# Sparse attention's front in a one-core transformer kernel: query norms as scale of the exponentials, compression in seven parts between tiles, compressed scores in a bank of their own

## The chip, the core and the metric

The program runs on one core of one Trainium2 chip, in one launch. The metric is the device time in microseconds (us), here the median of the runs of a program. Engines are named as the profile names them: PE is TensorE with its matmuls (PEld its weight loads), DVE VectorE, ACT ScalarE, POOL GpSimd, SP SyncE, whose queue issues the weight transfers.

## What is computed

The reference is a stack of eleven residual updates over 256 tokens (272 with 16 meta tokens in the second half), width 1024: a convolution module, sparse attention, gated linear attention, sliding window attention, each followed by a feed-forward block. The change concerns the sparse attention ("nsa") alone. Cut to what matters:

```python
q = partial_rope(rmsnorm(q, q_gain), positions)          # 16 heads of 64
k = partial_rope(rmsnorm(kv[:, 0], k_gain), positions)   # 3 kinds, 4 groups
v = kv[:, 1]
blocks = kv_c[:, :, :, blk_idx, :] + cmp_pos             # 15 blocks of 32 tokens, step 16
hid = gelu(einsum('cbgnf,cfe->cbgne', flat, cmp_w1) + cmp_b1)
comp = einsum('cbgne,cef->cbgnf', hid, cmp_w2)           # compressed keys and values
s_c = einsum(qc, k_cmp) * scale; p_c = masked_softmax(s_c, ...); o_c = p_c @ v_cmp
s_s = einsum(qc, k_s) * scale;   p_s = masked_softmax(s_s, ...); o_s = p_s @ v_s
s_w = einsum(qc, kw) * scale;    p_w = masked_softmax(s_w, ...); o_w = p_w @ v_w
o = g[0] * o_c + g[1] * o_s + g[2] * o_w                 # then o @ w_out
```

With 256 tokens all blocks of 64 are selected, so the second and third softmax are plain causal ones over two sets of keys.

## The kernel before

Weights stream from memory in tiles of 128x1024 through a ring of six slots. SP issues a transfer when the slot is free; ACT makes the high part of a tile (`split`, L1979), DVE the low part (L2119), five tiles ahead of PE (`ahead`). A product `gemm` is three matmuls for each of eight pieces (high by high, high by low, low by high, L1833), 24 instructions of 128x256 for a tile, into one PSUM bank. Each engine's work is written out by hand in its own order, and semaphores join them: `n_used` counts the small results that DVE has taken, `acc_used` the banks of tiles that it has emptied.

In the sparse attention, `nsa_pe` runs 12 key and value tiles, one gate tile and 8 query tiles (two heads each). Tiles take turns in the banks acc0 to acc3. Between tiles stand small products (`small`, `mean`): the rotation of a tile ("p", L648), its mean of squares per head as rows (L636, 16x256), and the factor of the norm spread back over the partitions ("r", L651). They take turns in three banks, mix1, mix2 and stat. DVE empties a tile (L925, L929, L945), applies the rotation (`rotated`, L904 to L909) and the factor (`scaled`, L914); ACT squares (L805) and takes roots (`rooted`, L812), DVE inverts them (`inverse`, L918). The keys' factors come between the query tiles, the queries' own factors after all of them.

After the last query tile PE does, in this order: rotation and mean of the last tile; the compression of keys and values, 128 matmuls of 64 rows by 128 columns of weights and 32 moving columns (L680), into acc0 and acc1; the bias of the positions (L685); the queries' factors ("r"), the fold of the two halves of the compression among them (L691); transposes of the gates (L698) and of the values (L706); the second compression product for keys (L712) and values (L715); the compressed scores, 16 matmuls in acc0 (L723). ACT evacuates, takes the gelu (L839, L843) and copies the turned values (L846, L847).

Attention then goes in 16 pairs of units (two heads against one set of keys). For a pair PE makes the scores (`scores`, L737), DVE adds the mask and finds the minimum (`least`, L1001), ACT takes the exponential with that minimum as bias and its sum (L859), DVE multiplies by gate over sum (`normal`, L1015 to L1020), PE turns the probabilities (`turned`, L752), ACT copies them (L873) and PE multiplies by the values (`values`, L774, L776). Queries carry a sign of -1, so that the maximum is a minimum. The compressed softmax is done once for all heads (L974 to L978, L850, `compressed`, L987 to L992) and its probabilities are turned along with the first four pairs (L756).

Of the kernel before, what the change touches and what calls it, by code (L numbers as in the profile page):

```python
# [32 lines left out]
P = 128  # L33
D = 1024
KD = D // P
# [104 lines left out]
def build(nc, a, out, upto):  # L140

    with ExitStack() as ctx:
# [358 lines left out]
        def area(n):  # L501
# [45 lines left out]
        n_late, n_ev, n_fold = sem("n_late"), sem("n_ev"), sem("n_fold")  # L547
        n_mask, n_tr, n_vt, n_gt, n_hid, n_pos, n_gelu, n_comp, n_kc, n_vc = (
            sem("n_" + s) for s in ("mask", "tr", "vt", "gt", "hid", "pos", "gelu", "comp", "kc", "vc"))
# [7 lines left out]
        for _i in range(6):  # L557
            SMALL += [("p", 6 + _i), ("r", _i)]
        SMALL += [("p", i) for i in (12, 13)] + [("r", i) for i in range(6, 14)]
# [66 lines left out]

        def nsa_pe(pe, gemm, begin, opening):
            pe.wait_ge(shape_ok, 11)

            def mean(m):  # L630

                g = m % 6 if m < 6 else m - 6
                pe.wait_ge(n_sq, m + 1)
                if m == 6:
                    pe.wait_ge(n_root, 1)
                nc.tensor.matmul(mix[0][0:16, 0:SEQ], nhead[:, 15 - 2 * g:31 - 2 * g], nsq[:, m % 8, :],  # L636
                                 start=(g == 0), stop=(m in (5, 13))).then_inc(n_mean, 1)

            def small(kind, m):
                n = SMALL.index((kind, m))  # L640
                if n >= 3:
                    pe.wait_ge(n_used, n - 2)
                dst = (mix[1], mix[2], stat)[n % 3][:, 0:SEQ]
                g = m if m < 6 else m - 6
                if kind == "p":
                    pe.wait_ge(n_a, m + 1)
                    v = nk[:, m, :] if m < 6 else nq[:, m - 6, :]
                    nc.tensor.matmul(dst, nrotg[:, m // 2 if m < 6 else 3, :], v, start=True, stop=True).then_inc(n_perm, 1)  # L648
                else:
                    pe.wait_ge(n_rec, 1 if m < 6 else 2)  # L650
                    nc.tensor.matmul(dst, nsel[g // 4][:, g % 4, :], nr[:, m // 6 if m < 12 else 1, :], start=True, stop=True).then_inc(n_bc, 1)  # L651

            begin(2, ("nsa_kv", 0), ("nsa_kv", 1))
            for t in range(2, 12):
# [4 lines left out]
                for m in KEY_AFTER.get(t, ()):  # L659
                    small("p", m)  # L660
                    mean(m)
            gemm("nsa_gate", xh, xl, META, None)
            for m in range(KD):
                gemm("nsa_q", xh, xl, META, None, first=m, last=m + 1)
                if m:
# [7 lines left out]

            pe.wait_ge(n_w, 32)
            pe.wait_ge(n_v, 2)
            for c in range(2):
                src = (nk, nv)[c]
                for l in range(16):
                    for h in range(2):
                        ins = nc.tensor.matmul(acc[h][:, 32 * c:32 * c + 32], nw1[DH * h:DH * h + DH, c, l].rearrange("p s e -> p (s e)"),  # L680
                                               src[DH * h:DH * h + DH, 0:2, l:SEQ:16], start=(l == 0), stop=(l == 15))
                        if c == 1 and l == 15:
                            ins.then_inc(n_hid, 1)
            for c in range(2):
                ins = nc.tensor.matmul(acc[2][0:DH, c:c + 1], npb[0:DH, DH * c:DH * c + DH], nunit[0:DH, :], start=True, stop=True)  # L685
            ins.then_inc(n_pos, 1)
            for m in range(6, 9):
                small("r", m)
            for h in range(2):
                pe.wait_ge(n_ev, 2 * h + 2)  # L690
                nc.tensor.matmul(acc[h][0:DH, 64:64 + 4 * NCMP], nfold, nev[:, h, :], start=True, stop=True).then_inc(n_fold, 1)  # L691
            for m in range(9, 14):
                small("r", m)

            pe.wait_ge(n_sig, 1)
            pe.wait_ge(n_used, len(SMALL))
            for qt in range(2):
                ins = nc.tensor.transpose(stat[:, P * qt:P * qt + P], tg[:, 1, META + P * qt:META + P * qt + P], ident[:])  # L698
            ins.then_inc(n_tr, 1)

            pe.wait_ge(n_v, 6)
            pe.wait_ge(n_gt, 1)
            for b in range(2):
                for kt in range(2):
                    for t in range(2):
                        ins = nc.tensor.transpose((stat, acc[3])[b][:, 256 * kt + P * t:256 * kt + P * t + P],  # L706
                                                  nv[:, 2 + 2 * b + t, P * kt:P * kt + P], ident[:])
                ins.then_inc(n_tr, 1)
            pe.wait_ge(n_gelu, 6)
            for h in range(2):  # L710
                for t in range(2):
# [1651 lines left out]
```

## Time and profile before

| | |
|---|---|
| median of 3 runs | 1815.43 us (1814.43 to 1819.96) |
| profiled execution, own time | 1822.71 us |
| its span in the profile | 1821.0 us |
| mean granted TensorE clock | 0.976 |
| busy, share of the span | PE 97%, PEld 92%, DVE 67%, ACT 50%, POOL 6% |
| chain that ended last | PE 86%, DVE 9%, ACT 2%, issue 2%, DMA 1% |
| sparse attention | key tiles from about 343 us, output product from 518.54 us |

Times of rows are counted from the span's start. The granted clock is a share of full speed, 1.00 for 2.4 GHz and 0.50 for 1.2 GHz. In the timeline a row gives start, duration, engine, line, operation, written and read tensors, shape and count; matmuls overlap, so that their spacing is read from starts, not from durations. A float32 matmul shows as two passes ("x2") of the array.

### The profile page before, as it was taken

Reading aid. Unit: us, or ns where it says so; the run is one execution under the profiler, and the core shown is the slowest. Engines: PE = TensorE matmul, PEld = TensorE weight load, DVE = VectorE, ACT = ScalarE, POOL = GpSimd, SP = SyncE. Lnnn points to the kernel's source line nnn. Section 1 sums busy time; section 2 is a strip of 40 time slices with the busy share of each in tenths; the row PEclk is TensorE's granted clock in tenths of the full one; section 3 lists DMA queues with packets and bytes.
Section 4 is the critical chain, followed back from the end, with each engine's and each line's share of the span. In section 5 each row is a group of like instructions: output and inputs, shape, how many; then the busy total and the mean of one; then the engine's idle time right before and its main releaser. Section 6 shows DMA issues by size and latency. Waiting matters only on the chain.

```text
span 1821.0 us, 33032 instructions
## 1 busy us (share of the span) xinstructions
PE 1773.7 (97%) x13528; PEld 1673.1 (92%) x13528; DVE 1224.9 (67%) x2058; ACT 916.1 (50%) x1608; POOL 111.7 (6%) x149
## 2 busy tenths in 40 slices
PE   7999999999899999999999999999999998999998
PEld 6999998888579998999999789999999997699998
DVE  7977786774777666766556367665577657767664
ACT  7656455442765455444445445444554545555452
POOL 2001320200010001000000010000000010000000
PEclk9999999996899999999999899999999998999999
DMA  5205655541025566555544134555365563145553
GB/s 172 85 32 186 232 185 198 186 146 40 1 93 188 185 194 200 177 175 176 190 139 140 62 124 140 173 174 186 128 198 183 185 207 106 47 138 192 186 194 126
DMA packets 76470, 276.36 MB, mean 152 GB/s; under 512 B 8672, under 2 KB 9824, under 8 KB 76192
## 3 DMA queue, kind: packets, MB, share of 16 engines
q1 hardware_dynamic: 75168, 270.57, 45.1%
q0 software_dynamic: 288, 2.30, 0.4%
q8 instruction: 108, 1.77, 0.4%
q10 hardware_dynamic: 864, 1.38, 0.2%
q14 instruction: 42, 0.34, 0.1%
HBM read 273.16 MB, written 1.05 MB: 151 GB/s over the span
## 4 chain that ended last, share of the span: by engine, by line
PE 86%; DVE 9%; ACT 2%; issue 2%; DMA 1%; ACTq 0%; DVEq 0%
PE acc L1833 42%; PE mix L1833 18%; PE acc L1829 5%; PE acc L1830 3%; DVE scr L405 3%; DVE wl L2119 2%; PE acc L1853 2%; DMA arrived<-in_w 1%; PE mix L1934 1%; PE stat L1884 1%; PE mix L1853 1%; PE mix L1925 1%; PE mix L774 1%; PE acc L1925 1%; ACT wh L1979 1%
## 5 line engine op out<-in xcount | busy, mean ns | idle before, releaser
L2119 DVE TENSOR_TENSOR wl<-arrived,wh 128x1024 fp32r<-128x1024 f32 x514 | 636.3, 1238 | 395.8 <-ACT wh L1979 382.5
L1979 ACT ACTIVATE wh<-arrived 128x1024 fp32r<-128x1024 f32 x514 | 542.1, 1058 | 594.9 <-DMA arrived<-in_w 594.2
L1833 PE MATMUL acc<-xh,wh 128*128 128x256 f32 (+1 forms) x1504 | 430.1, 286 | 0.1
L1833 PE MATMUL acc<-xh,wl 128*128 128x256 f32 (+1 forms) x1504 | 427.7, 284 | 0.0
L1833 PE MATMUL acc<-xl,wh 128*128 128x256 f32 (+1 forms) x1504 | 427.3, 284 | 0.0
L1833 PE MATMUL acc<-hx,wh 128*128 128x256 f32 (+1 forms) x1664 | 302.9, 283 | 0.0
L1833 PEld LDWEIGHTS acc<-xh,wh 128*128 128x128 f32 x1504 | 285.0, 189 | 6.3 <-issue 5.2
L1833 PEld LDWEIGHTS acc<-xh,wl 128*128 128x128 f32 x1504 | 285.2, 190 | 0.0
L1833 PEld LDWEIGHTS acc<-xl,wh 128*128 128x128 f32 x1504 | 284.0, 189 | 0.2
L1833 PE MATMUL mix<-xh,wh 128*128 128x256 f32 (+1 forms) x960 | 276.6, 288 | 1.0 <-DVE wl L2119 0.9
L1833 PE MATMUL mix<-xh,wl 128*128 128x256 f32 (+1 forms) x960 | 275.0, 286 | 0.0
L1833 PE MATMUL mix<-xl,wh 128*128 128x256 f32 (+1 forms) x960 | 274.8, 286 | 0.0
L1833 PEld LDWEIGHTS acc<-hx,wh 128*128 128x128 f32 x1664 | 257.7, 188 | 0.4 <-issue 0.4
L1833 PE MATMUL acc<-hx,wl 128*128 128x256 f32 (+1 forms) x832 | 236.0, 284 | 0.0
L1833 PEld LDWEIGHTS mix<-xh,wh 128*128 128x128 f32 x960 | 183.6, 191 | 4.1 <-issue 2.5
L1833 PEld LDWEIGHTS mix<-xh,wl 128*128 128x128 f32 x960 | 183.8, 191 | 0.0
L1833 PEld LDWEIGHTS mix<-xl,wh 128*128 128x128 f32 x960 | 183.1, 191 | 0.2
L1833 PEld LDWEIGHTS acc<-hx,wl 128*128 128x128 f32 x832 | 156.3, 188 | 0.0
L1829 PE MATMUL acc<-hx,wh 128*128 128x512 f32 x416 | 146.3, 396 | 0.9 <-DVE hx L894 0.9
L1830 PE MATMUL acc<-hx,wl 128*128 128x256 f32 x416 | 116.6, 280 | 0.0
L1829 PEld LDWEIGHTS acc<-hx,wh 128*128 128x128 f32 x416 | 78.1, 188 | 19.5 <-DVE hx L894 1.2
L1795 POOL TENSOR_TENSOR sumsq<-sq 128x256 f32<-128x256 f32 (+1 forms) x11 | 11.9, 1082 | 1297.6 <-ACT sq L2062 882.1
(450 smaller groups left out, 2257.2 us busy)
## 6 DMA issues: line engine op xcount, KB each, us to landing
arrived<-in_w SPq DMA_DIRECT2D x514, 512.0 KB, 3.4
scr<-in_cmp_w POOLq DMA_DIRECT2D x1, 2048.0 KB, 9.3
x<-in_x ACTq DMA_DIRECT2D x4, 272.0 KB, 7.0
out<-x SPq DMA_DIRECT2D x8, 128.0 KB, 1.8
par<-in_par ACTq DMA_DIRECT2D x1, 235.0 KB, 7.3
scr<-in_positions POOLq DMA_DIRECT2D x1, 128.0 KB, 6.4
scr<-in_cmp_w POOLq DMA_DIRECT2D x1, 32.0 KB, 10.0
scr<-in_w_gate POOLq DMA_DIRECT2D x1, 32.0 KB, 2.0
```

The costliest lines, as they stand in the source:

```text
L405: nc.vector.scalar_tensor_tensor(cw[:, j % 2, n % 2, :], cu[:, j, n:n + SEQ], col("conv_w", CONV * j + n), cw[:, j % 2, n % 2, :], ALU.mul ...
L774: nc.tensor.matmul(dst[:, 0:SEQ], nvt[:, b, DH * g:DH * g + DH], nPT[:, n % 4, 0:SEQ], start=(b == 0 and j < 2), stop=False)
L1795: step(pool.tensor_tensor(sumsq[:, c:], sq[:, 0, c:], sq[:, 1, c:], ALU.add))
L1829: nc.tensor.matmul(bank(name, t)[:, 0:2 * SEQ], wh[:, h.slot, w], hx[:, :, k, META:], start=(k == 0), stop=False)
L1830: ins = nc.tensor.matmul(bank(name, t)[:, 0:SEQ], wl[:, h.slot, w], hh[:, k, META:], start=False, stop=(k == kt - 1))
L1833: ins = nc.tensor.matmul(bank(name, t)[:, 0:L - c], w_part[:, h.slot, w], v_part[:, k, c:], start=(k == 0 and w_part is wh and v_part is h ...
L1853: nc.tensor.matmul(bank(name, t)[:, 0:L - c], w_part[:, slot, k * P:(k + 1) * P], hi[:, k, c:], start=(k == 0 and w_part is wh), stop=False)
L1884: ins = nc.tensor.matmul(stat[:, 0:L - c], ones[:], sq[:, k, c:], start=(k == 0), stop=(k == KD - 1))
L1925: ins = nc.tensor.matmul(bank(name, t)[:, 0:L - c], w_part[:, slot, w], v_part[:, k, c:], start=(k == 0 and w_part is wh and v_part is xh) ...
L1934: nc.tensor.matmul(mix[0][:, 0:P], ones[:], ident[:], start=True, stop=True)
L1979: nc.scalar.activation(wh[:, h.slot, :], raw(h.slot), ACT.Copy).then_inc(w_hi, 1)
L2119: nc.vector.tensor_tensor(wl[:, h.slot, :], raw(h.slot), wh[:, h.slot, :].bitcast(F32), ALU.subtract).then_inc(w_lo, 1)
```

## The change

It does six things, all in the sparse attention.

- Query factors are no longer multiplied into the queries. The mean of squares of a query tile is taken with tokens on partitions (two products of 128 columns of weights and 2 moving columns, into mix0 as 128x32), its root and reciprocal are columns, and the factor goes into the exponential's scale (`nqm`), into the minima (one more small multiplication for a pair of units) and into the centred compressed scores (one more multiplication each).
- Keys' factors are asked for one query tile earlier: the first stands behind query tile 0.
- The compression is done in seven parts: values behind key tiles 4, 7, 8 and 11, keys behind query tiles 2, 3 and 4, in banks of their own, acc3 and stat. Its evacuation, fold, gelus and second products follow behind query tiles 4, 5 and 6, and so do the turned gates, the bias and the turned values, which DVE now copies.
- So key and gate tiles take turns in three banks, query tiles in two, and the small products in two, mix1 and mix2.
- The compressed scores have acc2 to themselves: six of eight query tiles are done right behind the last tile, two behind the first pair's scores. Queries are released tile by tile (`n_q`).
- DVE takes the minima by pairs of units, in another order at the start, and the split of one weight tile moves from beside the last query tile to ahead of the second normalisation. ACT copies the compressed values, which DVE did.

The core of the diff:

```diff
+            if name in ("nsa_kv", "nsa_gate"):
+                return acc[t % 3]
+            if name == "nsa_q":
+                return acc[(t + 1) % 2]
...
+        VALUE_PARTS = {4: (0, 4), 7: (4, 8), 8: (8, 12), 11: (12, 16)}
+        KEY_PARTS = {2: (0, 5), 3: (5, 10), 4: (10, 16)}
+        nqroot, nqr, nqm = (sumsq[:, 32 * n:32 * n + 32] for n in range(3))
+        hidden = (acc[3], stat)
...
+                    for qt in range(2):
+                        c = 16 * qt + 2 * (m - 6)
+                        ins = nc.tensor.matmul(mix[0][:, c:c + 2], nsq[:, m % 8, P * qt:P * qt + P], nhead[:, 15:17], start=True, stop=True)
+                    ins.then_inc(n_mean, 1)
...
+            def compress(c, first, end):
+                src = (nk, nv)[c]
+                for l in range(first, end):
+                    for h in range(2):
+                        ins = nc.tensor.matmul(hidden[h][:, 32 * c:32 * c + 32], nw1[DH * h:DH * h + DH, c, l].rearrange("p s e -> p (s e)"),
+                                               src[DH * h:DH * h + DH, 0:2, l:SEQ:16], start=(l == 0), stop=(l == 15))
...
                 if m:
                     small("p", 5 + m)
                     mean(5 + m)
-                if 0 < m < 7:
-                    small("r", m - 1)
+                if m < 6:
+                    small("r", m)
+                if m in KEY_PARTS:
+                    pe.wait_ge(n_used, SMALL.index(("r", 1)) + 1)
+                    compress(0, *KEY_PARTS[m])
...
+            pe.wait_ge(n_kc, 2)
+            compressed_scores(0, 6)
             pe.wait_ge(acc_used, TILE["nsa_q"] + 8)
             small("p", 13)
             mean(13)
...
+            pe.wait_ge(n_used, len(SMALL))
             scores(0)
+            compressed_scores(6, KD)
             scores(1)
             scores(2)
...
-                    nc.scalar.activation(nP[:, n % 4, s], nS[:, n % 4, s], ACT.Exp, scale=-1.0, bias=nstat[:, at_:at_ + 1],
+                    nc.scalar.activation(nP[:, n % 4, s], nS[:, n % 4, s], ACT.Exp, scale=nqm[:, r:r + 1], bias=nstat[:, at_:at_ + 1],
                                          accum_out=nstat[:, 48 + at_:49 + at_]).then_inc(n_exp, 1)
...
             exps(0)
             exps(1)
+            values_out()
+            compressed_exps()
...
+                    step(nc.vector.reciprocal(nqr, nqroot))
+                    step(nc.vector.tensor_scalar(nqm, nqr, -1.0, None, ALU.mult))
...
             least(0)
+            centred(0)
+            centred(1)
+            compressed(0)
+            normal(0)
             least(1)
-            compressed(0)
             compressed(1)
             least(2)
-            least(3)
-            for p in range(PAIRS):
+            ahead(BASE["nsa_q"] + 7)
+            for p in range(1, PAIRS):
                 normal(p)
```

Three places show how the instructions move. The first is PE between query tiles 0 and 1, then 1 and 2. Before, tile 1 (acc2) is the first with anything behind it: rotation, mean, first key factor.

```order
L1833 MATMUL acc2<-xh,wl 128x256
L648 MATMUL mix1<-sq,ts 128x256 [waits n_a,n_used]
L636 MATMUL mix0<-scr 16x256 [waits n_root,n_sq]
L651 MATMUL mix2<-y,tu 128x256 [waits n_rec,n_used]
L1833 MATMUL acc3<-xh,wh 128x256 [waits acc_used,w_lo]
```

With the change the factor (L668) stands behind tile 0 (acc1), ahead of tile 1 (acc0).

```order
L1921 MATMUL acc1<-xh,wh 128x256
L1921 MATMUL acc1<-xl,wh 128x256
L1921 MATMUL acc1<-xh,wl 128x256
L668 MATMUL mix1<-y,tu 128x256 [waits n_rec,n_used]
L1921 MATMUL acc0<-xh,wh 128x256 [waits acc_used,w_lo]
```

What moved is the wait for `n_rec`, the reciprocal of the keys' means, by one tile.

The second is PE behind the last query tile. Before, what stands between the compression (its last row is the first here) and the compressed scores (L723):

```order
L680 MATMUL acc1<-y,scr 128x32
L685 MATMUL acc2<-scr 64x1 x2
L651 MATMUL stat<-y,tu 128x256 [waits n_rec,n_used]
L691 MATMUL acc0<-scr 64x60 [waits n_ev]
L698 MATMUL stat<-ident,tg 128x128 [waits n_used,n_sig]
L706 MATMUL stat<-ident,y 128x128 [waits n_gt,n_v]
L712 MATMUL acc2<-scr 64x16 [waits n_gelu]
L715 MATMUL mix0<-scr 128x64 x4
L723 MATMUL acc0<-scr,sq 128x32 [waits n_kc]
```

Now, from the last query tile's rotation (L665) and mean (L654) to the second pair's scores:

```order
L665 MATMUL mix1<-sq,ts 128x256 [waits n_a,n_used]
L654 MATMUL mix0<-scr 128x2 [waits n_sq]
L746 MATMUL acc2<-scr,sq 128x32 [waits n_q,n_kc]
L746 MATMUL acc2<-scr,sq 128x32 [waits n_q]
L665 MATMUL mix2<-sq,ts 128x256 [waits n_a,n_used,acc_used]
L768 MATMUL acc1<-scr,sq 128x128 [waits n_q,n_used]
L768 MATMUL acc0<-scr,sq 128x128 [waits n_q]
L768 MATMUL mix2<-scr,sq 128x128 [waits n_q,n_csub]
```

Compression, factors, transposes and second products are gone from here; the compressed scores come ahead of the last rotation.

The third is DVE at the start of attention. Before, centring (L974 to L978) is ahead of the first minima (L1001), and the first normalisation (L1015) behind four units' minima and both compressed softmaxes (L987):

```order
L974 TENSOR_TENSOR scr<-acc0,scr 128x256 [waits n_cs]
L978 TENSOR_TENSOR scr<-scr 128x256 [waits dve_step]
L1001 ISA y,scr<-acc1,scr 128x128 [waits n_s,n_tr,n_mask]
L987 TENSOR_REDUCE scr<-scr 128x16 [waits n_cexp,n_late]
L1001 ISA y,scr<-mix2,scr 128x128 [waits n_s]
L1015 RECIPROCAL scr<-scr 128x4 [waits n_exp]
```

Now the reciprocal of the query factors (L978 of the changed kernel), minima (L1083), their factor (L1089), centring with its factor (L1052, L1058), one compressed softmax (L1067), the normalisation (L1101), and the moved split (L2207):

```order
L978 RECIPROCAL sumsq<-sumsq 128x32 [waits n_root,n_q]
L1083 ISA y,scr<-acc1,scr 128x128 [waits n_tr,n_s,n_mask,dve_step]
L1089 TENSOR_TENSOR scr<-scr,sumsq 128x4 [waits dve_step]
L1052 TENSOR_TENSOR scr<-acc2,scr 128x256 [waits n_cs]
L1058 TENSOR_TENSOR scr<-scr,sumsq 128x256 [waits dve_step]
L1067 TENSOR_REDUCE scr<-scr 128x16 [waits n_cexp,n_late]
L1101 RECIPROCAL scr<-scr 128x4 [waits n_exp]
L1083 ISA y,scr<-mix2,scr 128x128 [waits n_s]
L2207 TENSOR_TENSOR wl<-arrived,wh 128x1024 [waits w_hi]
```

The first normalisation moved ahead of the second pair's minima; the split came in behind the third pair's.

## Rows read from the trace of the kernel before

**Rows 1.** Chain of waits, query tiles: start, us, engine, tensor written, line, count.

```profile
398.26 0.43 PE stat L648 x2
398.70 0.54 PE mix L636 x2
399.23 0.62 PE mix L651 x2
...
418.25 3.01 PE acc L1833 x24
```

**Rows 2.** Timeline of PE, first rows of each half of the compression.

```profile
423.32 3.77 PE L680 MATMUL acc<-scr 64*128 64x32 f32 x64
...
426.92 6.31 PE L680 MATMUL acc<-y,scr 64*128 64x32 f32 x64
```

**Rows 3.** Windows: stretch, length, busy (x) of PE, PEld, DVE, ACT, POOL, clock, DMA.

```profile
427.00:428.00 1.00, 1.00 (x20) 1.00 (x18) 0.36 (x1) 0.00 (x0) 0.00 (x0) 0.86 0.00 0
```

**Rows 4.** Chain of waits, from the compression's end to the compressed scores.

```profile
433.22 0.51 PE acc L685 x4
...
436.59 0.61 PE acc L691 x4
...
442.37 0.68 PE stat L698 x2
443.47 1.09 PE stat L706 x4
444.55 0.85 PE acc L706 x4
445.41 0.55 PE acc L712 x8
445.96 1.91 PE mix L715 x8
448.35 7.05 PE acc L723 x32
```

**Rows 5.** Timeline of DVE: a weight split, first centring, second pair's normalisation.

```profile
421.87 1.23 DVE L2119 TENSOR_TENSOR wl<-arrived,wh 128x1024 fp32r<-128x1024 f32 x1
...
455.42 0.43 DVE L974 TENSOR_TENSOR scr<-acc,scr 128x256 f32<-128x256 f32 x1 [5.44 <-PE acc L723]
455.88 0.42 DVE L977 TENSOR_REDUCE scr<-scr 128x16 f32<-128x256 f32 x1
...
466.10 0.17 DVE L1015 RECIPROCAL scr<-scr 128x4 f32<-128x4 f32 x1
```

**Rows 6.** Timeline of PE, first transposes of the second pair.

```profile
469.98 0.55 PE L752 MATMUL acc<-ident,scr 128*128 128x128 f32 x3
```

**Rows 7.** Timeline behind the gate tile: gate out, table load, root, reciprocal.

```profile
387.62 0.42 DVE L937 TENSOR_TENSOR tg<-acc,rx 128x256 f32<-128x256 f32 x1 [0.97 <-PE acc L1833]
...
389.47 1.28 ACT L812 ACT_TABLE_LOAD   x1
...
390.76 0.47 ACT L812 ACTIVATE ry<-mix,eps 16x256 f32<-16x256 f32 x1
...
391.26 1.74 DVE L918 RECIPROCAL y<-ry 16x256 f32<-16x256 f32 x1 [0.55 <-ACT ry L812]
```

**Rows 8.** Windows around an idle PE in the gated linear attention.

```profile
1000.00:1004.60 4.60, 2.09 (x20) 1.68 (x19) 4.45 (x9) 2.02 (x3) 0.00 (x0) 1.00 0.37 122
1004.60:1008.00 3.40, 3.40 (x19) 3.07 (x18) 0.48 (x3) 2.59 (x6) 0.00 (x0) 0.50 0.00 0
```

**Rows 9.** Groups of ACT by form: count, busy us, mean ns, idle before.

```profile
L859 ACT ACTIVATE scr<-y,scr 128x256 f32<-128x256 f32 x32 | 16.3, 509 | 0.0
...
L358 ACT ACTIVATE scr<-scr,par 128x256 f32<-128x256 f32 x8 | 4.7, 588 | 0.5 <-DVE scr L423 0.5
```

**Rows 10.** Timeline of ACT, copies that begin two rounds of the loop.

```profile
492.45 0.49 ACT L873 ACTIVATE scr<-acc 128x384 f32<-128x384 f32 x1 [0.28 <-PE acc L752]
...
495.61 0.49 ACT L873 ACTIVATE scr<-acc 128x384 f32<-128x384 f32 x1 [0.55 <-PE acc L752]
```

More of the change, by code:

```diff
@@ L667, in nsa_pe, with compressed_scores @@
                     mean(5 + m)
-                if 0 < m < 7:
-                    small("r", m - 1)
+                if m < 6:
+                    small("r", m)
+                if m in KEY_PARTS:
+                    pe.wait_ge(n_used, SMALL.index(("r", 1)) + 1)
+                    compress(0, *KEY_PARTS[m])
+                if m == 1:
+                    small("gates", 0)
+                elif m == 3:
+                    small("place", 0)
+                elif m in (5, 6):
+                    small("values", m - 5)
+            def compressed_scores(first, end):
+                for j in range(first, end):
+                    pe.wait_ge(n_q, j + 1)
+                    for qt in range(2):
+                        c = 256 * qt + 32 * j
+                        ins = nc.tensor.matmul(acc[2][:, c:c + 32], nq[:, j, P * qt:P * qt + P], nkc[:, j // 4].rearrange("p h n -> p (h n)"),
+                                               start=True, stop=True)
+                if end == KD:
+                    ins.then_inc(n_cs, 1)
+            pe.wait_ge(n_kc, 2)
+            compressed_scores(0, 6)
             pe.wait_ge(acc_used, TILE["nsa_q"] + 8)
@@ L672, in nsa_pe @@
             mean(13)
[L674 to L708, printed above, removed]
@@ L845, in nsa_act, with values_out @@
-            act.wait_ge(n_tr, 3)
-            nc.scalar.activation(nvt[:, 0, :], stat[:, :], ACT.Copy).then_inc(n_vt, 1)
-            nc.scalar.activation(nvt[:, 1, :], acc[3][:, :], ACT.Copy).then_inc(n_vt, 1)
-            for h in range(2):
-                act.wait_ge(n_csub, h + 1)
-                nc.scalar.activation(ncs[:, h], ncs[:, h], ACT.Exp, scale=-1.0).then_inc(n_cexp, 1)
+            nc.scalar.activation(root[:, 0:1], eps[:, 0:1], ACT.Exp)
+            def values_out():
+                act.wait_ge(n_comp, 1)
+                for r in range(4):
+                    nc.scalar.activation(nvc[:, :, r, :], hidden[1][:, 256:512].rearrange("p (g d) -> p g d", g=4), ACT.Copy,
+                                         scale=rowmask[:, r:r + 1]).then_inc(n_vc, 1)
@@ L852, in exps, with compressed_exps @@
+            def compressed_exps():
+                for h in range(2):
+                    act.wait_ge(n_csub, h + 1)
+                    nc.scalar.activation(ncs[:, h], ncs[:, h], ACT.Exp, scale=-1.0).then_inc(n_cexp, 1)
             def exps(n):
@@ L954, in nsa_dve @@
+                if m:
+                    rotated(5 + m, 1)
+                if m < 6:
+                    scaled(m)
+                if m == 1:
+                    gates()
+                elif m == 3:
+                    place()
+                elif m in (5, 6):
+                    values_turned(m - 5)
             rotated(13)
             inverse(1)
-            dve.wait_ge(n_pos, 1)
-            nc.vector.tensor_tensor(nbias[0:DH, :], acc[2][0:DH, 0:2], par[0:DH, COL["cmp_b1"]:COL["cmp_b1"] + 2], ALU.add).then_inc(n_pos, 1)
```

247 lines of the change are left out of this document (149 added, 98 removed).

## The prediction

> **What bounds the kernel now.** I read the page first: TensorE (PE) is busy nearly all of the span and carries the chain that ended last, so whatever the change adds to PE between dense tiles counts in full. Then I read the granted clock by windows, to find where the sparse attention runs PE at half speed, the chain of waits over the same stretch, and the timeline of VectorE (DVE) and ScalarE (ACT) for what is late next. The reader is to see three stretches.
>
> 1. The query tiles. A tile is 3.01 us of dense matmuls plus 0.43 for its rotation, 0.54 for its mean of squares and 0.62 for one factor spread over the partitions, in a row on PE with nothing between [rows 1].
> 2. The front proper. After the last query tile (its matmuls end at 418.25 + 3.01 = 421.26; I call this T) come 128 narrow compression matmuls. The first 64 passes take 426.92 - 423.32 = 3.60 us, 56 ns each, at full clock [rows 2]; then the granted clock falls from 2.4 to 1.2 GHz within the window 427 to 428 [rows 3], and everything up to the first units of attention is paid at half speed: 0.22 us a pass in the compressed scores (7.05 over 32) [rows 4].
> 3. The attention loop, from 466.10, where DVE takes up the second pair of units (its normalisation) [rows 5], and 469.98 = T + 48.7, where PE turns that pair [rows 6].
>
> So T + 48.7 is the mark to measure against. The front is a chain of small steps at half clock; most of it needs no result of the last query tile.
>
> **The change, part by part.** First what is put between the dense tiles, all at full clock.
> - Compression in seven parts: 128 passes at 56 ns [rows 2], 7.2 us.
> - Bias, fold, transposes of the gates, of the values (two groups), and the two products with the second weights: 0.51 + 0.61 + 0.68 + 1.09 + 0.85 + 0.55 + 1.91 = 6.20 us at half clock [rows 4], so 3.1 us at full.
> - The mean of a query tile becomes two products with 128 columns of weights and 2 moving columns. No row has that shape; it is between 0.22 us (four passes like the compression's 56 ns) and 0.44 us (four like the compressed scores' 0.22 at half clock, 0.11 at full). I take 0.44, whose weights are as large. Against 0.54 that saves 0.1 on six tiles: -0.6.
> - Six factors for keys stay; eight for queries go, and were all in stretch 2.
> - The key and gate tiles use three banks, query tiles two. The third key tile finds its bank not yet emptied behind DVE's first reciprocal of the layer: 0.3 us once, my estimate, at most 1. For query tiles DVE empties a bank well within one tile, so nothing. Small results go through two banks instead of three; each waits for the one two before it, which DVE has taken by then. I cost that at nothing; if DVE fell one operation behind, it would be 0.4 us a tile (0.43, [rows 5]).
>
> **A new wait.** The first key factor is asked for after query tile 0 instead of tile 1. It needs the root and the reciprocal that begin only when the gate tile is out: DVE at 387.62, table load 389.47, root 390.76, reciprocal 391.26 + 1.74 = 393.00 [rows 7]. Tile 0 ends about 3 us after 387.5, at 390.5. PE stands for 2.5 us, and the tiles behind it with it. What does that do to the clock? In the row of 1000 to 1004.6, PE is busy 2.09 of 4.60 us, idle 2.5, and the stretch after it runs at 0.50 [rows 8], the 1.2 GHz level. I take one such stretch of 3.4 us: half of it, 1.7, is lost.
>
> Sum up to T': 7.2 + 3.1 - 0.6 + 0.3 + 2.5 + 1.7 = **14.2 us later** than T.
>
> **After T'.** Counted from T' (a DVE operation over 128x256 starts 0.46 after the one before, a small one about 0.2 [rows 5]):
> - DVE empties the tile, makes one product of rotation and copies the compressed keys twice: +1.4. PE can start the compressed scores then: 24 of the 32 passes at 0.11, +4.0; rotation and mean of the last tile, +5.0.
> - DVE's three rotation steps, +6.0; reciprocal and negation of the query factors (128x32 now), +6.5. The 1.74 us reciprocal over 16x256 [rows 7] and all eight spreads leave the chain.
> - Then DVE does, in another order, the same set that it did from 455.42 to 466.10 [rows 5], 10.7 us with few waits: two centrings, two compressed softmaxes, three pairs of minima, one normalisation. Added: two multiplications (0.46 each), three small ones with a step (0.25 each), the split of a weight tile that is moved here from beside the last query tile (1.23, [rows 5]), and a wait of some 0.6, since ACT first copies the compressed values and only then takes the compressed exponentials. +20.6 for the second normalisation, which was at T + 44.8.
> - PE cannot turn the second pair before +22. Its own way is longer, since it has stood mostly idle from +7 and works at half clock: first pair, ACT's copies, values, scores. +24.0, and 0.5 more until the clock is back. **+24.5, where it was +48.7: 24.2 us won.**
>
> ACT's table loads grow by one (the exponential's, behind the last root) and another pair moves between query tiles 5 and 6. A switch is seen as 1.28 us, and the function starts at once behind it: load at 389.47, root at 390.76 [rows 7]. The four extra microseconds on ACT in tile 5 lie beside a PE tile of over 5 us: nothing. The Trainium skill ("ScalarE: Activation LUTs", What ACT_TABLE_LOAD costs) counts about 1380 ns of drain on top of each load. By that the last load would end 0.2 us behind the first minima and ACT's block in tile 5 would reach some 2 us into tile 6; the total would be about 0.8 us later. The rows show no drain, so I leave it out.
>
> No DMA moves; the sequencer's order and POOL's are unchanged, POOL only clears its buffer earlier. The moved split is awaited by the output product's fifth tile, 50 us later.
>
> **The loop.** The scale of the exponential becomes a column instead of a constant. An activation with one column as operand takes 509 ns at 128x256, one with two 588 [rows 9]; so 0.08 x 4 = 0.32 us a pair on ACT. ACT comes round every 3.16 us (492.45 to 495.61) and is idle 0.28 and 0.55 of it [rows 10]: covered in one pair, just short in the other, 0.04 us in six pairs. DVE adds 0.25 a pair to about 2.8. I take +0.5 in all; uncovered it would be 15 x 0.32 = 4.8.
>
> **Sum.** 14.2 - 24.2 + 0.5 = -9.5 us. The profiled execution took 1822.7 us, so it would take 1813.2; it stands 7.3 above the median of the runs, 1815.4, from which the same difference gives **1805.9 us**.
>
> **Rivals.**
> *The stall costs no clock, and the tail keeps its own.* For: the tiles around the stall are dense, and the price of the tail holds about 1 us of work at half clock that might still run at full; against: the row of 1004.6 [rows 8]. 1.7 + 1.0 less: 1803.
> *The loop pays.* ACT and DVE are near its period and wait for each other in turn. For: idle of only 0.28 us; against: PE, not ACT, sets the 3.16. +4.8: 1810.5.
> *Clock falls between tiles (the slow side).* With narrow matmuls, transposes and 2-column products in each gap, PE's dense share in a tile drops from 3.0 of 4.6 us to 3.0 of some 5.5, and the clock fell 4.4 us after dense work ended at 423.3 [rows 2, 3]. The Trainium skill ("TensorE: Matmul & The Clock Gate", A second HAM failure mode: psum-queue depth-cycling) tells of a kernel that idled briefly between groups through cycling banks and lost its full clock again and again; in this trace the query tiles with small work in three banks stayed at full clock. Each stretch at 0.50 loses 1.7 us; three more give 1811. From six more the gain is gone, and with nine of the some twenty in the key and query stretch the time is 1821. This decides if the seven parts look idle to the chip, as the 64x32 stream did.
> *The change does not do what it says.* The compressed work leaves the front, yet the second pair waits as long, because DVE's and ACT's steps behind the last tile (T + 6.5 to + 22) do not shrink as reckoned: say 6 us longer, 1812.
>
> **How the numbers follow.** A difference under 0.3% (5.4 us) can hardly be told from none here. Forecast 0.50, no clock loss 0.17, loop 0.12, clock between tiles 0.13 (half of it slow), not as it says 0.08. Faster: 0.48 + 0.17 + 0.05 + 0.03 + 0.03 = 0.76; slower 0.07; within 0.3%: 0.17. The forecast's own bounds are +-4 (mean 0.22 to 0.44, bank wait 0 to 1, tail +-2.5). Range 1799 to 1813, with the first three rivals' middles in it.
>
> **What would show it.** Right: a PE gap of 2.5 us at the first factor and a half-clock stretch behind it; compression passes of 56 ns between tiles; last query tile 14 us later; second pair turned 24 to 25 us behind it; loop period 3.16 to 3.2. Wrong: several stretches at 0.50 between 355 and 435 us, a period above 3.3, or DVE waiting for compressed scores or exponentials by more than 2 us.

## The result and the profile after

| | before | after the change |
|---|---|---|
| median, timed side by side | 1817.45 us (20 runs, 1810.23 to 1824.55) | 1813.22 us (20 runs, 1808.05 to 1822.05) |
| ratio of the two | | 0.9972, 95% interval 0.9959 to 0.9985 |
| profiled execution, own time | 1822.71 us | 1811.26 us |
| its span, mean granted clock | 1821.0 us, 0.976 | 1809.1 us, 0.985 |
| last query tile's matmuls end (T), from the first mean matmul of this layer | +72.9 | +89.8 |
| second pair of units turned, from T | +48.7 | +23.8 |
| from there to the output product (the loop) | 48.6 us | 51.1 us |
| output product begins | +170.2 | +164.7 |

The change is faster by 0.28% (about 5 us; the interval is 2.7 to 7.5), where 9.5 us was forecast. The prediction held that less than 0.3% can hardly be told from none and gave it a chance of 0.17; with twenty runs of each, the interval lies clear of 1. The lower four rows are positions in the one profiled execution of each, counted from the mean-of-squares matmul that stands ahead of the key tiles (348.36 us before, 348.76 after): front and loop together give 16.9 - 24.9 + 2.5 = -5.4 us there, which is what the timed runs show. The profiled executions lie further apart (11.4 us) than the medians; where the rest is, a later part says.

The chain of waits of the changed kernel, query tiles to the first units (start, us, engine, tensor written, line, count; the fields are those of [rows 1]):

```profile
393.06 0.43 DVE tg L1013
...
394.90 1.28 ACT L843
396.20 0.47 ACT ry L843
396.69 1.75 DVE y L976
398.58 0.67 PE mix L668 x2
399.25 4.56 PE acc L1921 x24
403.81 0.43 PE mix L665 x2
404.24 0.34 PE mix L654 x4
404.58 0.62 PE mix L668 x2
...
408.41 0.43 PE mix L665 x2
408.84 0.34 PE mix L654 x4
409.18 0.62 PE mix L668 x2
411.05 3.04 PE acc L1921 x24
...
420.85 0.62 PE mix L668 x2
422.94 4.55 PE acc L1921 x24
...
435.72 2.86 PE acc L1921 x24
```

Five things are to be seen. The gate tile's root and reciprocal are the same steps as in [rows 7], but now PE stands behind them at 398.58. The dense tile behind that, 24 matmuls, takes 4.56 us instead of 3.0. The mean of a query tile is 0.34 us (0.54 in [rows 1]). Between 409.80, where the factor ends, and 411.05 stand the 20 passes of a key part (a product is two passes: the whole compression is 64 products and 128 passes, where the text ahead of the result counts 128 matmuls; its price goes by passes and is not touched). And a second dense tile, at 422.94, takes 4.55. The windows around both, and on through the loop (columns as in [rows 3]):

```profile
399.50:403.00 3.50, 3.50 (x19) 3.50 (x18) 0.92 (x2) 0.69 (x1) 0.00 (x0) 0.51 0.00 0
403.00:408.00 5.00, 5.00 (x39) 4.60 (x38) 3.39 (x7) 1.34 (x2) 0.00 (x0) 1.00 0.31 105
408.00:423.50 15.50, 15.50 (x149) 14.14 (x148) 9.68 (x19) 3.99 (x9) 0.46 (x1) 1.00 0.31 103
423.50:427.00 3.50, 3.50 (x19) 3.50 (x19) 0.06 (x1) 1.44 (x3) 0.50 (x1) 0.52 0.02 5
427.00:444.00 17.00, 16.05 (x131) 14.90 (x129) 9.55 (x20) 7.50 (x15) 0.00 (x0) 1.00 0.28 93
444.00:461.00 17.00, 11.06 (x54) 8.06 (x55) 14.93 (x58) 9.72 (x32) 0.00 (x0) 0.50 0.00 0
461.00:478.00 17.00, 14.51 (x116) 9.20 (x114) 13.65 (x67) 15.15 (x55) 0.00 (x0) 1.00 0.01 1
478.00:481.50 3.50, 3.50 (x18) 2.16 (x18) 2.45 (x12) 1.39 (x5) 0.00 (x0) 0.51 0.00 0
```

The clock column is 1.00 (2.4 GHz) but for four stretches at 0.50 (1.2 GHz): two lie on dense query tiles, with PE busy all through, one is the tail behind T (17 us, where the kernel before had 41), and one, at 478, is inside the loop, where there was none.

ACT grouped by form over 440 to 520 us, then the second group in the kernel before, then ACT's timeline where the loop lost most (idle before a row in brackets). [rows 9] has the first group's 509 ns of before:

```profile
L907 ACT ACTIVATE scr<-y,scr,sumsq 128x256 f32<-128x256 f32 x32 | 19.1, 598 | 0.0
L907 ACT ACTIVATE scr<-y,scr,sumsq 128x128 f32<-128x128 f32 x32 | 15.8, 495 | 6.5 <-DVE scr L1089 6.5
...
L885 ACT ACT_TABLE_LOAD x1 | 1.3, 1283 | 0.0
```

```profile
L859 ACT ACTIVATE scr<-y,scr 128x128 f32<-128x128 f32 x32 | 13.0, 406 | 2.9 <-DVE scr L1001 2.7
```

```profile
474.15 0.49 ACT L923 ACTIVATE scr<-acc 128x384 f32<-128x384 f32 x1 [0.89 <-PE acc L783]
...
479.96 0.49 ACT L923 ACTIVATE scr<-acc 128x384 f32<-128x384 f32 x1 [2.30 <-PE acc L783]
```

The second column as operand costs each exponential 0.09 us. In the middle of the loop pairs still come every 3.16 us; but from the turn of the fifth pair to that of the sixth it takes 5.46 (4.40 before), to the next 3.93 (3.16), and the last two, which have no scores beside them, 3.13 and 2.86 (2.78 and 2.49). Pairs are counted from one here; two of the expectations below count them from nought. The 5.81 us between the two copies above are that place. The chain of waits there, from the exponentials to the sixth pair's turn, in the kernel before and in the changed one:

```profile
478.76 1.74 ACT scr L859 x8
...
483.46 0.65 PE mix L765 x4
...
485.62 0.49 PE acc L752 x3
```

```profile
471.17 2.10 ACT scr L907 x8
...
476.50 0.65 PE mix L796 x4
...
479.09 0.83 PE acc L783 x3
```

From the start of the exponentials to PE's next product it is 4.70 us before and 5.33 now: 0.36 more on ACT, and 0.27 more on DVE behind it, for the small multiplication of the minima. From that product to the turn it is 2.16 and 2.59, with the half-clock stretch of 478 in it.

### The profile page after: what moved, and what is told of

Same layout as the page of the kernel before. It is cut to its first block, busy times and chain, and to the rows that moved or that the text cites. A ratio compares the mean times of both kernels' runs of the same rounds, so it can differ in the third digit from the quotient of the medians.

```text
span 1809.1 us, 33069 instructions
## 1 busy us (share of the span) xinstructions
PE 1754.9 (97%) x13528; PEld 1662.0 (92%) x13528; DVE 1221.0 (67%) x2067; ACT 923.6 (51%) x1613; POOL 113.8 (6%) x149
## 4 chain that ended last, share of the span: by engine, by line
PE 85%; DVE 9%; ACT 3%; DMA 2%; issue 1%; ACTq 0%; DVEq 0%
PE acc L1921 43%; PE mix L1921 19%; PE acc L1917 5%; PE acc L1918 3%; DVE scr L409 3%; PE acc L1941 2%; DVE wl L2207 2%; DMA arrived<-in_w 1%; PE mix L2022 1%; PE stat L1972 1%; PE mix L1941 1%; ACT scr L907 1%; PE mix L2013 1%; PE acc L1963 1%; ACT wh L2067 1%
## 5 line engine op out<-in xcount | busy, mean ns | idle before, releaser
L2207 DVE TENSOR_TENSOR wl<-arrived,wh 128x1024 fp32r<-128x1024 f32 x514 | 633.6, 1233 | 396.3 <-ACT wh L2067 383.0
L1883 POOL TENSOR_TENSOR sumsq<-sq 128x256 f32<-128x256 f32 (+1 forms) x11 | 11.7, 1060 | 1296.9 <-ACT sq L2150 875.5
```

The lines of the kernel that those rows point to most:

```text
L2207: nc.vector.tensor_tensor(wl[:, h.slot, :], raw(h.slot), wh[:, h.slot, :].bitcast(F32), ALU.subtract).then_inc(w_lo, 1)
```

## The experiments

Ten runs were made: the two kernels of the result once more, seven others, one of these twice. Each was timed or profiled beside the kernel before. In the table, T and the pairs are counted as above; "stretches" are those at half clock that begin between the query tiles; "ratio" is to the kernel before, with its 95% interval. Where only one execution was made there is no ratio.

| kernel | ratio | T | stretches | T to 2nd pair | loop |
|---|---|---|---|---|---|
| before, again | | 72.9 | none | 48.5 | 48.6 |
| the change | 0.9972 (0.9959-0.9985) | 89.8 | 2 | 23.8 | 51.1 |
| the change, again | 0.9968 (0.9953-0.9984) | 91.0 | 2 (one of 6.8 us) | 25.4 | 51.5 |
| factors later | 0.9950 (0.9931-0.9970) | 86.3 | 1 | 23.3 | 49.9 |
| few key products | | 83.4 | none | 25.4 | 51.4 |
| factor in the minima | 0.9954 (0.9934-0.9974) | 89.7 | 2 | 22.9 | 48.8 |
| minima, column of -1 | 0.9981 (0.9959-1.0002) | 89.8 | 2 | 23.6 | 51.1 |
| both edits | 0.9948 (0.9927-0.9968) | 89.4 | 3 | 22.9 | 48.8 |
| both edits, again | | 86.3 | 1 | 24.9 | 48.8 |
| key parts in one gap | 0.9948 (0.9928-0.9968) | 87.7 | 1 (6.8 us) | 23.4 | 48.8 |
| narrow work inside tiles | 0.9928 (0.9915-0.9942) | 85.7 | none | 24.9 | 48.8 |

**The two unchanged kernels again.** The changed one had

> The changed kernel once more, unchanged, for what differs from one execution to the next. If the clock falls between query tiles are caused by what stands there, a half-clock stretch (0.50) comes again behind the first key factor and again in the gap of query tiles 4 and 5, the last query tile ends 89 to 90 us behind the layer's mean of squares (89.80 in the first profile, 72.90 in the kernel before), and the output product begins at 164 to 166 (164.74 and 170.18). If they are chance, one or both are missing or elsewhere, and the two marks move by 1.6 us for each.

Measured: ratio 0.9968, T at 91.0, output product at 167.9, later than both marks of the expectation. The stretch at the stall began inside it this time and was 6.8 us long, and the one further on came a tile earlier:

```profile
396.50:403.50 7.00, 5.97 (x24) 5.35 (x25) 2.71 (x4) 1.53 (x3) 0.00 (x0) 0.54 0.12 49
417.00:421.00 4.00, 4.00 (x23) 3.98 (x23) 0.80 (x3) 1.06 (x1) 0.00 (x0) 0.57 0.01 2
```

So the same program loses clock between its tiles at places that differ from one execution to the next. The kernel before had

> The kernel before, unchanged, for how far one profiled execution stands from another. The front and the loop should repeat: last query tile at +72.9, second pair turned 48.7 us behind it, loop 48.6 us, within 1 us. If the difference of 7 us behind the attention is the clock's chance falls (theory), the stretches at half clock after 900 us differ from the first profile in number and length; rival: they are set by the kernel and repeat, 6.8 + 3.4 + 6.8 + 6.8 us again.

T, tail and loop repeated within 0.2 us. The rival was right on the later stretches, as far as two profiles show: 6.8 + 3.4 + 6.8 + 6.8 us at half clock between 950 and 1030 us, as in the first.

**Key factors a tile later.** Two factors behind query tile 1, then one a tile; the gates' transposes move ahead:

```diff
+        FACTORS = {1: (0, 1), 2: (2,), 3: (3,), 4: (4,), 5: (5,)}
...
-                if m < 6:
-                    small("r", m)
+                for r in FACTORS.get(m, ()):
+                    small("r", r)
```

> The first key factor goes back behind query tile 1 (two factors there), the turned gates take its place behind tile 0. Theory: PE no longer stands for the reciprocal (2.6 us) and keeps full clock behind it (1.6 us): last query tile ends 4.2 us earlier, output product begins 4.2 us earlier, ratio to the kernel before lower by 0.0023 than the changed kernel's. Rival A: the stall goes but the clock falls elsewhere in the query tiles: 2.6 us. Rival B: the front's end is set by DVE and ACT and PE's gain is taken back there: under 1 us.

T came to 86.3, 3.5 earlier: the 2.72 us stall is gone, two waits of 0.44 and 0.21 us on DVE took part of its place, and one stretch instead of two stood between the tiles. That is the stall (2.0 us net) and one stretch (1.5). The ratio fell by 0.0018 beside the change run again, with overlapping intervals.

**Few key products.** Of the sixteen steps of the key compression only the first and the last are computed; the values' are all there.

```diff
                 for l in range(first, end):
+                    if c == 0 and l not in (0, 15):
+                        continue
```

> Leaves out 14 of 16 steps of the key compression (28 of 32 matmuls; compressed keys are not the reference's). Theory: the second half-clock stretch, between query tiles 4 and 5, comes from the narrow key products in the gaps; without them the gaps of tiles 2, 3 and 4 shrink by 0.5, 0.5 and 0.6 us for their 8, 10 and 10 matmuls at 56 ns, and no stretch at 0.50 lies between query tile 2 and the last: last query tile 3.2 us earlier. Rival: transposes and 2-column products do it, or it follows the first fall: the stretch stays, 1.6 us earlier in all.

The stall was there in full, yet no half-clock stretch stood between the tiles at all:

```profile
385.00:433.50 48.50, 45.14 (x361) 41.72 (x360) 31.46 (x57) 21.79 (x35) 0.96 (x1) 1.00 0.36 118
433.50:454.00 20.50, 14.56 (x72) 11.96 (x71) 13.79 (x56) 8.74 (x27) 0.00 (x0) 0.51 0.02 6
```

T was 83.4: 3.1 less of clock and 3.3 less of passes (twice what was expected, as each of the 28 matmuls left out is two passes). With one profile this shows that the stall does not cost clock every time; it doesn't show that the key products caused the loss behind it.

**The query factor taken in the minima.** DVE's minimum already takes a scale, so it can be the factor's column; the exponential gets its constant back and DVE's small multiplication goes.

```diff
-                    nc.scalar.activation(nP[:, n % 4, s], nS[:, n % 4, s], ACT.Exp, scale=nqm[:, r:r + 1], bias=nstat[:, at_:at_ + 1],
+                    nc.scalar.activation(nP[:, n % 4, s], nS[:, n % 4, s], ACT.Exp, scale=-1.0, bias=nstat[:, at_:at_ + 1],
...
-                        ins = nc.vector.tensor_tensor_reduce(nS[:, n % 4, s], score_bank(n)[:, s], nmask[:, s], 1.0, 3e38, ALU.add,
+                        ins = nc.vector.tensor_tensor_reduce(nS[:, n % 4, s], score_bank(n)[:, s], nmask[:, s], nqr[:, r:r + 1], 3e38, ALU.add,
...
-                nc.vector.tensor_tensor(v, v, factor, ALU.mult).then_inc(n_min, 2)
+                ins.then_inc(n_min, 2)
```

> The query factor goes into the scale operand of DVE's masked minimum (a column), the exponential keeps the constant scale -1, and the small multiplication with its step behind each pair's minima falls away. Theory: the loop's 2.5 us of loss are ACT's second column operand (0.08 to 0.1 us on each of 64 exponentials) where ACT is not covered by PE, plus DVE's small step: pair 1 turned to output product goes from 51.1 back to 48.6 to 49.5 us; output product 1.5 to 2.5 us earlier, exponentials at 509 ns. Rival: the column slows DVE's minima by as much as it saves (0.1 us on each of 64), and the loop stays above 50.5.

The loop went to 48.8 us, the step from the fifth pair to the sixth to 4.64, and the stretch at half clock inside the loop was gone. ACT and DVE by form, over 440 to 520 us, in this kernel:

```profile
L907 ACT ACTIVATE scr<-y,scr 128x256 f32<-128x256 f32 x32 | 16.3, 508 | 0.0
```

```profile
L1084 DVE CUSTOM_DVE_ANT_0 y<-acc,scr,sumsq 128x256 f32<-128x256 f32 x24 | 11.5, 479 | 0.0
```

The column is not free on DVE either (479 ns, and 420 for the same minima in the changed kernel). In the steady pairs and the last two DVE has room for it; in the step to the sixth pair it hasn't, and the 4.64 there are 0.24 more than the 4.40 of before.

**Minima with the factor, exponentials with a column of -1.** This gives ACT its second column back and leaves DVE as in the kernel above; the diff is against that kernel.

```diff
                     step(nc.vector.reciprocal(nqr, nqroot))
+                    step(nc.vector.tensor_scalar(nqm, nqr, 0.0, -1.0, ALU.mult, ALU.add))
...
-                    nc.scalar.activation(nP[:, n % 4, s], nS[:, n % 4, s], ACT.Exp, scale=-1.0, bias=nstat[:, at_:at_ + 1],
+                    nc.scalar.activation(nP[:, n % 4, s], nS[:, n % 4, s], ACT.Exp, scale=nqm[:, r:r + 1], bias=nstat[:, at_:at_ + 1],
```

> The query factor in the minima, as before in that run, but ScalarE's exponentials again take their scale from a column (which holds -1), so ScalarE has the 0.08 us each and VectorE has neither the small multiplication nor the step ahead of it. If ScalarE's second column is what the loop pays for: loop 50.5 to 51.5 us as in the changed kernel, last two pairs 3.13 and 2.86, the pair behind the fourth 5.4 or more. If VectorE's extra step is: loop 48.8, last two pairs 2.78 and 2.49. If both have to be there: between, about 49.5.

Loop 51.1, fifth pair to sixth 5.53, last two 3.13 and 2.87, and a half-clock stretch at 474.8 inside the loop again. Beside the kernel above only ACT's column differs, and 2.3 of the 2.5 us are back: 1.1 are the exponentials', the rest is the half-clock stretch. That stretch came in four of the five profiles with the column (not with later factors) and in none of the seven without it, so it goes with the column, though not every time. The rows show this; the timed intervals of the two kernels overlap. The run does not show that DVE's small multiplication is free, since slower minima stand in its place: from the normalisation behind the exponentials to the outputs' low part (`hx`) DVE takes 2.82 us in the changed kernel, 2.79 in this one and in the one above, and 2.55 in the kernel before. So DVE's part is 0.2 to 0.3 us either way, at that one pair.

**Both edits,** the later factors and the factor in the minima, run twice:

> The key factors asked for a tile later and the query factor taken in the minima, together. If the two losses are independent (the theory), they add: last query tile at about +86.3 as in the run with later factors alone (the changed kernel: +89.8 to +91.0), second pair turned 23 us behind it, loop about 48.8 us, output product at about +158 from the first mean, and a median 4 to 6 us below the changed kernel's (about 1807, some 10 us below the kernel before). Rival: they recover the same microseconds, since both are in the end a matter of when the clock falls; then the median is that of either edit alone, about 0.995 of before, not 0.993.

> The kernel with both edits, unchanged, one more profile. If whether a gap of 2.6 to 2.9 us is followed by half clock differs from one execution to the next (theory), the half-clock stretches between query tiles differ from the first profile's three in number or place, each worth 1.5 us of T, and T + 1.54 per stretch fits 84.7. If the program fixes it, they repeat: behind gaps 1, 2 and 4, T at +89.4.

Loop and tail did as each edit did alone. T did not: 89.4 in the first profile, with three stretches, and 86.3 in the second, with one. Less 1.54 us a stretch, both are 84.7. The windows of the first profile, and of the second:

```profile
399.80:403.50 3.70, 3.70 (x21) 3.70 (x21) 2.02 (x5) 1.06 (x1) 0.00 (x0) 0.60 0.00 0
403.50:407.00 3.50, 3.50 (x35) 3.05 (x34) 2.38 (x4) 0.42 (x1) 0.00 (x0) 0.94 0.42 147
407.00:410.50 3.50, 3.50 (x20) 3.50 (x19) 0.85 (x2) 1.06 (x1) 0.00 (x0) 0.55 0.02 7
...
420.60:424.00 3.40, 3.40 (x19) 3.40 (x19) 0.44 (x2) 1.81 (x5) 0.92 (x1) 0.56 0.02 5
```

```profile
385.00:412.80 27.80, 27.15 (x234) 25.02 (x235) 18.40 (x31) 11.26 (x14) 0.00 (x0) 1.00 0.41 133
412.80:416.30 3.50, 3.50 (x19) 3.50 (x19) 0.37 (x2) 1.06 (x1) 0.00 (x0) 0.52 0.01 2
416.30:436.50 20.20, 19.57 (x168) 18.11 (x168) 12.58 (x25) 9.55 (x20) 0.96 (x1) 1.00 0.31 99
```

The timed ratio, 0.9948, is no clear sum of the two edits' (0.9950 and 0.9954; from the change's 0.9968 in that group they would add up to 0.9936); its interval holds both that and the ratio of either alone.

**Key parts in one gap** (on both edits):

```diff
-        KEY_PARTS = {2: (0, 5), 3: (5, 10), 4: (10, 16)}
+        KEY_PARTS = {4: (0, 16)}
```

> As the run with both edits, but the 64 key products of the compression stand in one gap (behind query tile 4) instead of three. Theory that it is the narrow work in every gap that lets the clock fall between tiles: gaps behind tiles 2 and 3 return to about 1.5 us, the gap behind tile 4 grows to some 4.5 to 5 us; the half-clock stretch between query tiles 3 and 5 then comes right behind that one gap, and T stays at about +86. Rival that a stretch of 3.6 us of narrow passes is too short to matter and that three short ones matter by their sum: no stretch at half clock between tiles, T at +84.7. If only the number of narrow passes before a point counts, the stretch stays where it is, at 415.

The gaps behind tiles 2 and 3 went to 1.3 and 1.65 us, and no stretch began there. The one behind tile 4 fell to half clock in its midst and took 6.96 us:

```profile
385.00:416.00 31.00, 30.35 (x248) 27.60 (x246) 21.38 (x36) 12.62 (x16) 0.00 (x0) 1.00 0.39 136
416.00:423.00 7.00, 7.00 (x60) 6.94 (x59) 0.92 (x3) 1.91 (x5) 0.96 (x1) 0.52 0.01 5
```

The clock followed the long gap, as the first theory said, though it fell inside it and lasted two stretches; T was 87.7 and not 86.

**Narrow work inside the tiles** (on both edits). The same matmuls, but the key products, the second factor and the transposes of gates and values are issued after the third, fourth or sixth of a dense tile's eight blocks:

```diff
+            BETWEEN["nsa_q", 1, 3] = lambda: small("gates", 0)
+            BETWEEN["nsa_q", 2, 3] = lambda: small("r", 1)
+            BETWEEN["nsa_q", 3, 2] = lambda: keys(0, 4)
+            BETWEEN["nsa_q", 3, 5] = lambda: keys(4, 8)
+            BETWEEN["nsa_q", 4, 2] = lambda: keys(8, 12)
+            BETWEEN["nsa_q", 4, 5] = lambda: keys(12, 16)
+            BETWEEN["nsa_q", 6, 3] = lambda: small("values", 0)
+            BETWEEN["nsa_q", 7, 3] = lambda: small("values", 1)
```

> As the run with both edits, with the same work on TensorE, but the key products of the compression, the second key factor and the transposes of gates and values are issued in the middle of dense query tiles (behind their third, fourth or sixth block) instead of all between two tiles, so that the gaps between tiles return to some 1.5 us behind tiles 2 to 4, 1.5 to 2.1 behind tile 1, and some 2.0 to 2.4 behind tiles 5 and 6. Theory that the clock falls behind a stretch of 2.5 us and more without dense work: no half-clock stretch between the query tiles, T at +84 to +85 (the run with both edits had three stretches and +89.4), second pair turned 23 us behind T, loop 48.8, median 2 to 4 us below that run's 1806. Rival that the share of narrow work over several tiles decides, wherever it stands: one to three stretches stay and T is 86 to 90, the median the same.

No stretch at half clock from the first key tile to the tail:

```profile
352.00:385.00 33.00, 32.87 (x265) 28.08 (x264) 22.09 (x36) 12.70 (x16) 0.00 (x0) 1.00 0.40 129
385.00:436.50 51.50, 50.43 (x420) 45.77 (x420) 31.82 (x58) 21.77 (x35) 0.96 (x1) 1.00 0.34 113
```

T was 85.7, 1.0 above the 84.7 that both edits would have with no stretch: a tile that is broken in two takes 1.62 + 1.62 = 3.24 us of dense matmuls instead of 3.0, one broken twice 1.26 + 1.26 + 0.91 = 3.43. The two tiles broken by the values' transposes took 3.00 and 2.95, so that it is less than that for the six tiles together. Even so its median is 1805.4 us beside 1818.0 of the kernel before. That no stretch fell rests on one profile. The interval of its ratio lies wholly below that of the change, so this version beats both kernels; against the one with both edits it is unresolved.

**The gaps counted.** In the profiles of all these kernels but the last, take each gap between the dense matmuls of two neighbouring query tiles, and look whether half clock began in it or on the tile behind it:

| gap | profiled gaps | with a half-clock stretch |
|---|---|---|
| up to 2.0 us | 28 | 0 |
| 2.3 us | 9 | 0 |
| 2.5 to 3.0 us | 34 | 9 |
| 3.3 us and more (the stall, or all key parts) | 6 | 5 |

It is a count of what stood ahead of a fall in this kernel, not a limit: 25 gaps of the third row had no fall behind them. The Trainium skill ("TensorE: Matmul & The Clock Gate", A second HAM failure mode: psum-queue depth-cycling) tells of a kernel whose brief pauses between groups lose the clock again and again; here the stall is one pause of 2.72 us and no such row of them, and the gap of 2.89 us in the changed kernel had no pause in it, only narrow matmuls, and it too stood ahead of a fall in the second profile.

## Why the prediction was off

The forecast was -9.5 us, 1805.9; measured were about -5 and 1813.2. Two of the 7.3 us are the base: the kernel before had a median of 1815.4 in its three runs and 1817.4 in the twenty beside the change. The other 5 are the difference itself. In the profiles the front's sum came out 2.7 us above the forecast, the loop 2.0 above and the tail 0.7 below, 4.0 together; the rest lies inside the timed interval. Two terms were mis-sized.

**The front's sum, T' = T + 14.2, was 16.9 (18.1 in the second profile).** This step failed, and the clock was half of it.
- Half-clock stretches between tiles: one was counted, 1.7 us. The first stands where it was expected, behind the stall; its cost is 4.56 - 3.03, 1.5, and not half the stretch, since dense matmuls start every 0.21 us there (twelve of them from 400.31 to 402.66) and every 0.12 at full clock. The second, on the tile at 422.94, was not in the forecast but in the rival "clock falls between tiles", as three or more. Together 3.1, so +1.4.
- Compression, 128 passes at 56 ns: the three key parts take 1.25, 1.24 and 1.47 us and the four value parts some 1.0 each, 8.0 in all instead of 7.2. The 56 ns came from 64 passes in one row and lack the joins of seven short series.
- Bias, fold, transposes and second products: 3.5 instead of 3.1, by the same chain. Means: 0.34 us instead of the 0.44 taken, inside its bounds; -1.2 instead of -0.6.
- The stall: PE idle 2.72 us, where 2.5 was worked out. Right in place, cause and size.
- The third key tile's wait for its bank: 0.13 us, where 0.3 was taken.
- These come to 16.2; 0.7 us was not traced to a row.

**The loop, +0.5, was +2.5.** The mechanism was named and priced (0.08 us an exponential; 0.09 measured), and the middle pairs stay at 3.16 as forecast. The term failed in size because it was worked out for the steady pairs alone. Where the split of the first outputs stands in the chain (fifth pair to sixth) or the scores are missing (last two), ACT's exponentials are on the path and nothing hides them. At the first place it is +1.1 (0.36 ACT's, 0.27 DVE's, 0.43 the clock's), at the step behind it +0.8 (the clock's), at the last two +0.35 and +0.37 (ACT's). The half-clock stretch lies over the first two. It is missing in the kernels without ACT's second column (48.8 us), and also with later factors, where the loop takes 49.9 with the column in place. So of the 2.5, 1.1 us is ACT's column, 0.2 to 0.3 DVE's multiplication, and some 1.2 the clock's (1.5 in the second profile). The prediction's own sign for the loop, a period of 3.16 to 3.2, held all the while. So the rival "the loop pays" was about half true, at 2.5 of its 4.8. The Trainium skill ("ScalarE: Activation LUTs", What ACT_TABLE_LOAD costs) gives about 93 ns for each operand that is a column; the groups by form agree, 598 - 509 = 89 and 495 - 406 = 89.

**The tail, T' + 24.5, was 23.8** in the first profile, 25.4 in the second, and 22.9 to 25.4 over all. As a sum it was right within its bounds, and in part by luck: compressed scores began at +1.4 as forecast and the query factors were ready at +7.1 (+6.5), but the second normalisation began only at +21.9 (+20.6), and PE's turn of that pair came 1.9 us behind it and not 3.9. How long half clock lasts behind T goes with it in all ten profiles of kernels with the changed front: 22.9 to 23.3 where it is 10.2 us, 23.4 to 23.8 where it is 17.1, 24.9 to 25.4 where it is 20.5. The table load behind the last root took 1.28 us and the function began 0.02 us later (444.03 + 1.28, then 445.33), so leaving the drain out of the sum was right too. Order on SP and POOL cost nothing visible.

With all three terms as the profiles give them the sum is 16.9 - 24.9 + 2.5 = -5.4.

**Why the profiled executions differ by 11.4 and not 5.4.** Between the start of the output product and the end, code that the change does not touch took 1302.4 us before and 1295.6 after; the layer itself began 0.4 us later in the changed kernel's profile, so that the spans differ by 11.9. All twelve profiles fall in line with the time at half clock between 940 and 1040 us:

| half clock there | profiles | output product to end |
|---|---|---|
| 23.8 us | before twice, few key products | 1302.4 to 1302.5 |
| 10.2 us | the change again, factors later, both edits again, inside tiles | 1296.9 to 1297.1 |
| 6.8 us | the change, factor in minima, column of -1, both edits | 1295.4 to 1295.6 |
| 3.4 us | key parts in one gap | 1293.3 |

The one kernel with 23.8 us that has the changed front shows that it is no property of the old front. The medians don't hold the 6.9 us: they differ by about as much as front and loop do. That the moment at which the later work arrives decides it is argued from this table, and wasn't tested by itself. For the forecast it was right to take a difference and put it on the median, and not on the profiled time.

## What to carry over

Work that is moved between dense matmuls to fill a front should be put in pieces that keep each gap short, or inside the tiles: inside them eight breaks cost 1.0 us together, and half clock stood behind 14 of the 40 gaps of 2.5 us and more, at 1.5 us each and more. A column in place of a constant is paid on the engine that takes it: put it where the chain of the loop's irregular pairs has room, since the steady pairs hide it and say nothing. And before a difference of a few microseconds is read out of two profiles, compare stretches that the change cannot reach.

## What the runs showed of the hardware

- Half clock fell on fully dense stretches of the same program at different places in two executions, 1.5 us for each 3.4 us stretch on a dense tile (matmuls every 0.21 us for 0.12).
- A DVE minimum over 128x256 with a column as its scale takes 479 ns, with a constant 420; an ACT exponential 598 with two columns, 509 with one.
- Breaking a dense tile's 24 matmuls for narrow ones costs up to 0.2 us a break, beside the narrow work (3.24 and 3.43 us for one and two breaks, 3.0 for none; T 1.0 us later for eight breaks).
